# A compact 32x32 triangular inverse in a hybrid decoder trunk, with a scale moved from GpSimd to VectorE and an output product reordered

**Trace summary.** One profiled execution on the slowest core, in us unless ns is written; L12 is line 12 of the kernel. 1 busy time (PEld: TensorE's weight loads), 2 busy tenths in 40 slices (PEclk: granted clock), 3 DMA queues, 4 the chain that ended last, 5 costly groups with the idle time before them and its releaser, 6 DMA issues.

```text
span 806.5 us, 13892 instructions
## 1 busy us (share of the span) xinstructions
PE 795.7 (99%) x5418; PEld 686.4 (85%) x5418; DVE 567.3 (70%) x746; ACT 472.8 (59%) x1061; POOL 207.3 (26%) x200
## 2 busy tenths in 40 slices
PE   7999999999999999999999999999999999999998
PEld 6999888888888878888899998888888888788886
DVE  6678779877476586676665887887856744957763
ACT  6868576666474554354467777664856646443541
POOL 1254103225042022321023611411441500316100
PEclk9999999999999999999999999999999999999999
DMA  8666355535554335465565563545444443554551
GB/s 239 216 201 199 124 157 158 155 109 155 131 158 132 116 120 187 127 194 174 153 202 168 173 199 112 160 156 157 132 130 131 131 133 106 177 175 143 183 182 53
DMA packets 73047, 125.17 MB, mean 155 GB/s; under 512 B 9757, under 2 KB 17047, under 8 KB 72983
## 3 DMA queue, kind: packets, MB, share of 16 engines
q1 hardware_dynamic: 72560, 124.23, 50.6%
q10 hardware_dynamic: 423, 0.06, 0.1%
HBM read 122.16 MB, written 1.05 MB: 153 GB/s over the span
## 4 chain that ended last, share of the span: by engine, by line
PE 93%; DVE 3%; ACT 2%; DMA 1%; issue 0%; SPq 0%; ACTq 0%; DVEq 0%
PE bank L766 22%; PE bank L768 22%; PE bank L767 22%; PE bank L748 3%; PE bank L750 3%; PE bank L749 3%; PE bank L857 2%; DVE w_lo L1432 2%; PE bank L976 2%; PE bank L910 1%; PE bank L987 1%; PE bank L796 1%; PE bank L871 1%; PE bank L985 1%; PE bank L887 1%; PE bank L878 1%
## 5 line engine op out<-in xcount | busy, mean ns | idle before, releaser
L1432 DVE TENSOR_TENSOR w_lo<-raw,w_hi 128x1024 fp32r<-128x1024 f32 (+4 forms) x240 | 301.9, 1289 | 94.2 <-ACT w_hi L1112 92.2
L1112 ACT ACTIVATE w_hi<-raw 128x1024 fp32r<-128x1024 f32 (+4 forms) x239 | 235.0, 1018 | 83.9 <-PE bank L768 73.9
L766 PE MATMUL bank<-w_hi,hT 128*128 128x512 f32 (+2 forms) x704 | 277.7, 394 | 3.0 <-DVE z L1442 2.6
L768 PE MATMUL bank<-w_hi,hT 128*128 128x512 f32 (+2 forms) x704 | 270.9, 385 | 0.0
L767 PE MATMUL bank<-w_lo,hT 128*128 128x512 f32 (+2 forms) x704 | 270.7, 385 | 0.0
L766 PEld LDWEIGHTS bank<-w_hi,hT 128*128 128x128 f32 x704 | 132.8, 189 | 28.3 <-DVE z L1442 3.0
L768 PEld LDWEIGHTS bank<-w_hi,hT 128*128 128x128 f32 x704 | 132.7, 188 | 25.5
L767 PEld LDWEIGHTS bank<-w_lo,hT 128*128 128x128 f32 x704 | 133.0, 189 | 22.9
L1855 POOL TENSOR_TENSOR sm<-sm,tab 128x8 f32<-128x8 f32 (+3 forms) x46 | 59.4, 1291 | 186.0 <-ACT dn L1307 78.9
L1367 ACT ACTIVATE at<-at,sm 128x128 f32<-128x128 f32 (+1 forms) x64 | 29.6, 464 | 51.2 <-DVE sm L1699 29.5
L748 PE MATMUL bank<-hT,w_hi 128*128 128x256 f32 x192 | 54.9, 286 | 0.0
(11 more groups left out here) (227 smaller groups left out, 1034.5 us busy)
## 6 DMA issues: line engine op xcount, KB each, us to landing
raw<-in_w_in SPq DMA_DIRECT2D x168, 512.0 KB, 4.2
raw<-in_w_branch SPq DMA_DIRECT2D x24, 512.0 KB, 4.4
raw<-in_w_out SPq DMA_DIRECT2D x16, 512.0 KB, 3.4
raw<-in_w_in SPq DMA_DIRECT2D x8, 384.0 KB, 5.5
raw<-in_w_in SPq DMA_DIRECT2D x8, 320.0 KB, 4.5
raw<-in_mla_w_kv_b SPq DMA_DIRECT2D x8, 256.0 KB, 2.8
raw<-in_mla_w_q_b SPq DMA_DIRECT2D x4, 384.0 KB, 3.3
xs<-in_x SPq DMA_DIRECT2D x2, 512.0 KB, 5.8
```

What stands on the lines that cost most here:

```text
L766: mm(o, src[0][:, a, tok], hi[:, k, :], start=starts and p == k == 0, stop=False)
L768: last = mm(o, src[1][:, a, tok], hi[:, k, :], start=False, stop=ends(u, p) and k == k1 - k0 - 1)
L1112: av(view(w_hi, q % SPLIT, k1 - k0, n), view(raw, q % RAW, k1 - k0, n), ACT.Copy).then_inc(hi_done, 1)
L1432: tt(view(w_lo, q % SPLIT, k1 - k0, n), view(raw, q % RAW, k1 - k0, n), view(w_hi, q % SPLIT, k1 - k0, n).bitcast(F32), ALU.subtract).then ...
```

**Timings so far.**

| | before |
|---|---|
| median of 3 runs | 808.62 us (808.62 to 808.91) |
| the profiled execution | 808.66 us, span 806.5 us |
| TensorE (PE) busy | 795.7 us, 99% of the span, 5418 matmul instructions |
| weight loads (PEld) busy | 686.4 us, 85% |
| VectorE (DVE) busy | 567.3 us, 70% |
| ScalarE (ACT) busy | 472.8 us, 59% |
| GpSimd (POOL) busy | 207.3 us, 26% |
| granted TensorE clock | 1.0 (2.4 GHz) |
| chain of waits that ended last | PE 93%, DVE 3%, ACT 2%, DMA 1% |
| PE waiting, all of it named | 3.2 + 1.5 us for DMA at the start, 2.6 us for the eviction of z by DVE (2 times), 0.4 us for hT by DVE |

**Reference program.**

```python
def chunk_gated_delta_rule(q, k, v, g, beta):
    B, S, H, dk = q.shape
    dv = v.shape[-1]
    C = DN_CHUNK
    N = S // C

    def chunks(t):
        t = jnp.moveaxis(t, 2, 1)
        return t.reshape(B, H, N, C, *t.shape[3:])

    q, k, v, g, beta = (chunks(t) for t in (q, k, v, g, beta))
    gc = jnp.cumsum(g, axis=-1)
    idx = jnp.arange(C)
    incl = idx[:, None] >= idx[None, :]
    strict = idx[:, None] > idx[None, :]
    decay = jnp.exp(jnp.where(incl, gc[..., :, None] - gc[..., None, :], -jnp.inf))
    k_beta = k * beta[..., None]
    lower = jnp.where(strict, jnp.einsum('bhncd,bhnmd->bhncm', k_beta, k) * decay, 0.0)
    rhs = jnp.concatenate([v * beta[..., None], k_beta * jnp.exp(gc)[..., None]], axis=-1)
    sol = lax.linalg.triangular_solve(lower + jnp.eye(C, dtype=lower.dtype), rhs, left_side=True, lower=True)
    u, w = sol[..., :dv], sol[..., dv:]
    qk = jnp.einsum('bhncd,bhnmd->bhncm', q, k) * decay

    def step(state, inp):
        q_i, k_i, u_i, w_i, gc_i, qk_i = inp
        v_new = u_i - jnp.einsum('bhcd,bhde->bhce', w_i, state)
        o_i = (jnp.einsum('bhcd,bhde->bhce', q_i * jnp.exp(gc_i)[..., None], state)
               + jnp.einsum('bhcm,bhme->bhce', qk_i, v_new))
        g_last = gc_i[..., -1:]
        state = (state * jnp.exp(g_last)[..., None]
                 + jnp.einsum('bhcd,bhce->bhde', k_i * jnp.exp(g_last - gc_i)[..., None], v_new))
        return state, o_i

    xs = tuple(jnp.moveaxis(t, 2, 0) for t in (q, k, u, w, gc, qk))
    state0 = jnp.zeros((B, H, dk, dv), jnp.float32)
    _, o = lax.scan(step, state0, xs)
    o = jnp.moveaxis(o, 0, 2).reshape(B, H, S, dv)
    return jnp.moveaxis(o, 1, 2)

# dilated_branch: the three groups are summed with weights of their softmax denominators
    wts = jax.nn.softmax(jnp.stack(lses, axis=0), axis=0)
    o = jnp.sum(wts[..., None] * jnp.stack(outs, axis=0), axis=0)
```

**Change tried.**

1. Levels 1 to 16 of the inverse work on the 32x32 diagonal blocks alone. The two diagonal blocks of each 64x64 matrix are copied by ScalarE into a compact layout (dn_Uc), so 32 matrices of 32x32 lie four to a column block, and a block of products is 32 products, each on a 32x32 tile of its own row and column group (by_rows): 64 instructions where there were 32. The last level uses the off-diagonal 32x32 block (across): 16 products, once for X and once for TX. ScalarE copies the diagonal blocks back to the 64x64 layout (dn_wide); VectorE clears the empty quarter and writes the off-diagonal block.
2. VectorE's operations at a level shrink from 512 to 256 elements a partition for X, and the two subtractions of TX become one of 512; GpSimd's mask shrinks to 256, and its last one is gone. Both halves of TX now write one bank.
3. The scale of the third dilated output moves from GpSimd (d_out) to VectorE (in d_add), and the prep behind unit 41 now runs between d_add and d_out.
4. The quarter-array products of the delta rule's output for both token tiles come first (dn_oc), then the products with the states (dn_o).

```diff
-    put(24, ("ahead",), ("dn_kkE",), ("dn_qkE",))
+    put(24, ("ahead",), ("dn_kkE",), ("dn_Uc",), ("dn_qkE",))
     put(25, ("dn_M", 0))
 
     for s in range(len(LEVELS)):
         put(26 + 2 * s, ("dn_X", s))
-        put(27 + 2 * s, *([("dn_M", s + 1)] if s < len(LEVELS) - 1 else [("dn_kd",)]), *([("dn_T1",)] if s == 0 else []), ("dn_TX", s))
+        put(27 + 2 * s, *([("dn_M", s + 1)] if s < LAST else [("dn_kd",)] if s == LAST + 1 else []), *([("dn_T1",)] if s == 0 else []), ("dn_TX", s))
+    put(28 + 2 * LAST, ("dn_wide",))
...
-    put(46, ("dn_o", 0), ("dn_o", 1))
+    put(46, ("dn_oc",), ("dn_o", 0), ("dn_o", 1))
...
+    put(41, ("d_add",), ("ahead",), ("d_out",))
...
-        return [3, 2] if 0 < a[0] < len(LEVELS) - 1 else [3]
+        return [3]
...
+        def compact(i, j, k, n=1):
+
+            a = i * NT * W + j * NT * H * CH + k * NT * H * SUB
+            return dn[:, a:a + n * NT * H * SUB].rearrange("p (b c) -> p b c", c=SUB)
+
+        d_Dt, X = chunked(0, 0), compact(0, 1, 0)
+        d_Us, d_Uc = compact(1, 0, 0), compact(1, 0, 1)
+        d_T, d_Tt, d_both = compact(1, 1, 0), compact(1, 1, 1), compact(1, 1, 0, 2)
         d_U, Aqk = chunked(2, 0), chunked(2, 1)
         d_TT = chunked(3, 0)
+        U_n, TT_n = (v.rearrange("p t h c -> p (t h) c") for v in (d_U, d_TT))
         wT, vnew = dnbuf(1), dnbuf(5)
         wT_c = wT.rearrange("p t (h c i) -> p (t h) c i", h=H, c=2)
+
+        def half_rows(c, i):
+
+            return slice(c * CH + i * SUB, c * CH + (i + 1) * SUB)
...
+            def by_rows(b, k, product):
+
+                for n in range(NT * H):
+                    for q in range(P // SUB):
+                        r = slice(q * SUB, (q + 1) * SUB)
+                        last = product(ps[b][r, (k * NT * H + n) * SUB:(k * NT * H + n + 1) * SUB], n, r)
+                return last
+
+            def across(b, product):
+
+                for n in range(NT * H):
+                    for c in range(2):
+                        lo, hi = half_rows(c, 0), half_rows(c, 1)
+                        last = product(ps[b][:, n * SUB:(n + 1) * SUB], n, lo, hi)
+                return last
+
             def dn_X(step, layer):
                 s = step[1]
-                pe.wait_ge(*after("gpsimd", ("dn_M", s), layer))
+                b = banks(step)[0]
+                if s <= LAST:
+                    pe.wait_ge(*after("gpsimd", ("dn_M", s), layer))
                 if layer == s == 0:
                     pe.wait_ge(start["tab_loaded"], 16)
                 if s == 1:
                     pe.wait_ge(*after("vector", ("dn_T1",), layer))
                 elif s > 1:
-                    pe.wait_ge(*taken(("dn_TX", s - 1), layer, 0))
-                blocks(step, layer, 0, lambda o, t, h, c, r: mm(o, d_Us[r, t, h, :], const("ident_c")[r, :] if s == 0 else d_T[r, t, h, :],
-                                                                start=True, stop=True))
+                    pe.wait_ge(*taken(("dn_TX", s - 1), layer))
+                pe.wait_ge(*free(step, layer))
+                if s > LAST:
+                    last = across(b, lambda o, n, lo, hi: mm(o[hi, :], U_n[lo, n, SUB:CH], d_T[lo, n, :], start=True, stop=True))
+                else:
+                    last = by_rows(b, 0, lambda o, n, r: mm(o, d_Us[r, n, :], const("ident_c")[r, :] if s == 0 else d_T[r, n, :], start=True, stop=True))
+                last.then_inc(bank_full[b], 1)
 
             def dn_TX(step, layer):
                 s = step[1]
+                b = banks(step)[0]
                 pe.wait_ge(*taken(("dn_X", s), layer))
                 if s > 0:
-                    pe.wait_ge(*taken(("dn_TX", s - 1), layer, int(s > 1)))
-                if len(banks(step)) == 2:
-                    blocks(step, layer, 0, lambda o, t, h, c, r: mm(o, d_TT[r, t, h, :], X[r, t, h, :], start=True, stop=True))
-                blocks(step, layer, len(banks(step)) - 1,
-                       lambda o, t, h, c, r: mm(o, X[r, t, h, :], const("ident_c")[r, :] if s == 0 else d_TT[r, t, h, :], start=True, stop=True))
+                    pe.wait_ge(*taken(("dn_TX", s - 1), layer))
+                pe.wait_ge(*free(step, layer))
+                if s > LAST:
+                    last = across(b, lambda o, n, lo, hi: mm(o[lo, :], X[hi, n, :], d_Tt[hi, n, :], start=True, stop=True))
+                elif s == 0:
+                    last = by_rows(b, 0, lambda o, n, r: mm(o, X[r, n, :], const("ident_c")[r, :], start=True, stop=True))
+                else:
+                    by_rows(b, 0, lambda o, n, r: mm(o, d_Tt[r, n, :], X[r, n, :], start=True, stop=True))
+                    last = by_rows(b, 1, lambda o, n, r: mm(o, X[r, n, :], d_Tt[r, n, :], start=True, stop=True))
+                last.then_inc(bank_full[b], 1)
 
             def dn_u(step, layer):
                 t = step[1]
                 wait_taken(step, layer, ("dn_bT", 2, t))
-                pe.wait_ge(*taken(("dn_TX", len(LEVELS) - 1), layer))
+                pe.wait_ge(*taken(("dn_TX", LAST + 1), layer))
+                pe.wait_ge(*after("scalar", ("dn_wide",), layer))
+                pe.wait_ge(*after("vector", ("dn_wide",), layer))
...
+            def dn_oc(step, layer):
+
+                for t in range(NT):
+                    made = ("dn_o", t)
+                    wait_taken(made, layer, ("dn_ws", 2 * t + 1), ("tr", "qg", t), ("dn_qk",))
+                    pe.wait_ge(*free(made, layer))
+                    b = banks(made)[0]
+                    for h in range(H):
+                        for c in range(2):
+                            r = slice(c * CH, (c + 1) * CH)
+                            mm(ps[b][r, h * P:(h + 1) * P], Aqk[r, t, h, :], hd(vnew, t, h)[r, :], start=h == 0, stop=False, skip_group_check=True)
+
             def dn_o(step, layer):
                 t = step[1]
-                wait_taken(step, layer, ("dn_ws", 2 * t + 1), ("tr", "qg", t), ("dn_qk",))
                 if layer == t == 0:
                     pe.wait_ge(start["zeros"], 1)
-
-                pe.wait_ge(*free(step, layer))
                 b = banks(step)[0]
                 o = [ps[b][:, h * P:(h + 1) * P] for h in range(H)]
-                for h in range(H):
-                    for c in range(2):
-                        r = slice(c * CH, (c + 1) * CH)
-                        mm(o[h][r, :], Aqk[r, t, h, :], hd(vnew, t, h)[r, :], start=h == 0, stop=False, skip_group_check=True)
...
+            def dn_Uc(step, layer):
+
+                act.wait_ge(*taken(("dn_kk",), layer))
+                for c in range(2):
+                    for i in range(2):
+                        r = half_rows(c, i)
+                        last = act.copy(d_Uc[r], U_n[r, :, i * SUB:(i + 1) * SUB])
+                last.then_inc(part("scalar", step), 1)
+
+            def dn_wide(step, layer):
+
+                act.wait_ge(*taken(("dn_TX", LAST), layer))
+                for c in range(2):
+                    for i in range(2):
+                        r = half_rows(c, i)
+                        last = act.copy(TT_n[r, :, i * SUB:(i + 1) * SUB], d_Tt[r])
+                last.then_inc(part("scalar", step), 1)
+
             def dn_kd(step, layer):
 
-                act.wait_ge(*after("gpsimd", ("dn_M", len(LEVELS) - 1), layer))
+                act.wait_ge(*full(("dn_X", LAST + 1), layer))
...
-                tt(X, chunk_bank(b), per_chunk(brk), ALU.mult).then_inc(bank_free[b], 1)
+                factor = per_head(brk.rearrange("p t h -> p (t h)"), SUB, NT * H)
+                if step[1] <= LAST:
+                    last = tt(X, small_bank(b), factor, ALU.mult)
+                else:
+                    for c in range(2):
+                        r = half_rows(c, 1)
+                        last = tt(X[r], small_bank(b)[r], factor[r], ALU.mult)
+                last.then_inc(bank_free[b], 1)
+
+            def small_bank(b, n=1):
+
+                return ps[b][:, 0:n * NT * H * SUB].rearrange("p (b c) -> p b c", c=SUB)
+
+            def over_small():
+
+                return const("ident_c").unsqueeze(1).broadcast_to([P, NT * H, SUB])
 
             def dn_T1(step, layer):
                 dve.wait_ge(*taken(("dn_X", 0), layer))
-                tt(flat_heads(d_T), over_blocks(const("ident_c")), flat_heads(X), ALU.subtract).then_inc(part("vector", step), 1)
+                tt(d_T, over_small(), X, ALU.subtract).then_inc(part("vector", step), 1)
 
             def dn_TX(step, layer):
                 s = step[1]
+                b = banks(step)[0]
+                dve.wait_ge(*full(step, layer))
                 if s == 0:
-                    dve.wait_ge(*full(step, layer))
-                    b = banks(step)[0]
-                    tt(flat_heads(d_TT), over_blocks(const("ident_c")), flat_heads(chunk_bank(b)), ALU.subtract).then_inc(bank_free[b], 1)
-                    return
-                for i, dst in enumerate((d_T, d_TT) if len(banks(step)) == 2 else (d_TT,)):
```

(65 more changed lines are left out.)

**Outcome.** New time over old: 0.9828, so faster.

The changed kernel took 794.78 us (794.21 to 795.01) against 808.62 us before: a ratio of 0.9828, interval 0.9813 to 0.9843, or 13.8 us less. The kernel is 1.7% faster, clear of the noise, inside the range given and 1.7 us under the forecast.

What follows compares the result with a forecast made beforehand. TensorE was taken as the bound; 9.4 us from the inverse, 2.6 from the wait for z and 0.3 from the output reorder sum to 12.3 us saved, so 796.3 us; predicted 796.5 us, range 789 to 808 us.

Steps and rivals of the forecast that it cites:

- The bound: Whole kernel: TensorE, busy 99% of the span, sets the time; smaller operations of VectorE, GpSimd and ScalarE count only through stalls.
- Twice the instructions, less time: Inverse blocks, 64 instructions for 32: spacing falls with columns and row groups; at 10 ns likeliest, 9.4 us saved in all.
- The way in which it would have been slower: Inverse: instructions cannot follow faster than 28.4 ns, 448 more a layer add 25.4 us, about 831 us; slower had chance 0.14.
- The proportional estimate of 7.1 ns: Inverse: spacing halved by columns and again by twice the row groups; a block takes 0.57 us, a layer 9.1 us.
- The wait for z: Unit 41: with the scale on VectorE behind z's eviction, TensorE's 1.30 us wait goes, 2.6 us over both layers.
- ScalarE's copies: Inverse: ScalarE's new copies fit in its idle time, with weights prepared four pieces ahead; no cost counted.
- The output order: Delta rule's output products: the reorder was counted as 0.3 us saved.

**Why the prediction was right, and which terms were off.**

The forecast was 796.5 us (the sum, 12.3 us saved, gave 796.3); 794.78 us were measured, 13.8 us less than the 808.62 us before. The main cause is TensorE's stream in the inverse: it shrank by 12.6 us over both layers, from 33.4 to 20.7. Only the change of the small blocks does that: the old inverse with all other parts of the change took 804.96 us.

**The bound.** TensorE was taken as the bound, so that only its stream and its stalls count. That held: it is busy 99% of the span before and after. VectorE was busy 10.8 us less and GpSimd 13.1 us less, and no wait of TensorE before the change names one of their operations in the inverse.

**Twice the instructions, less time.** The step was that the spacing of instructions falls with the columns and with the number of row groups. It held. A block of 64 instructions on 32x32 tiles takes 0.68 us from its first start to the next group where 32 instructions on 64x64 quarters took 1.08. With the same products over two groups at a time it takes 1.04 us, with one group at a time 1.84 us. Both factors stand in the starts. Before, two instructions in the same 64-row group started 58 to 59 ns apart; with half the columns it is 31 to 32 ns where one 32-row group works alone, and 34 to 36 ns where four share the time. Narrowing by itself is almost eaten up by the doubled number of instructions (1.04 us against 1.08, two groups in turn each), and the gain comes from four groups working side by side. In all these orders a product's row group is also its column group, so no run tells which of the two counts.

The way in which it would have been slower, a spacing that cannot fall under 28.4 ns, did not occur. The trace before already spoke against it: 28.4 ns was a mean, and the starts there lay 6 to 7 ns (to the other row group) and 51 to 52 ns apart in turn.

**The size of that term was too small.** The prediction took 10 ns an instruction and 0.76 us a block of 64, 9.4 us saved; 12.6 us were measured. The spacing was 8.9 ns (0.56 us from the first start of a block to the last, over 63), and a single block took 0.69 us on average. The larger part is elsewhere: eight times in the run two blocks of 64 follow each other, the two halves of a correction (TX), and these run into each other without a gap, 1.25 us on average instead of twice 0.76. That is 2.2 of the 3.2 us. The proportional estimate of 7.1 ns, beside which the 10 ns was a hedge, would have given 14.8 us, so the measured saving lies between the two. On packed products the page "TensorE: Matmul & The Clock Gate" of the Trainium skill (The mechanism) says that weight loads overlap matmuls in flight only where the row group differs, and that tiles start about 4 ns apart. The trace shows such an overlap (the 64 weight loads of a block take 0.64 us beside its matmuls), and for the second 6 to 7 ns at the head of a block. The same page of the Trainium skill (Wait — 56ns, not 53.3ns?) gives about 25 ns as the least distance of two starts; 64 instructions would then take 1.6 us (an estimate), and the trace shows 0.68, so this holds at most within a row group here.

**The wait for z.** The step was that GpSimd's scale of the third dilated output slows VectorE's preps (the splitting of weights), that z, a unit's result that VectorE evicts, comes late for it, and that 2.6 us come back. It held, at 3.1 us of TensorE's stream. With the scale alone put back on GpSimd, the two preps took 4.90 us again instead of 3.20, TensorE waited 1.29 us in each layer, and the kernel took 797.15 us. With the old inverse kept and the other parts of the change made, the wait was gone all the same. VectorE's added scale of 1.2 us cost TensorE nothing, since it lies behind the eviction of z.

**ScalarE's copies were said to fit in its idle time.** This step failed for one of the two copies. ScalarE's share is only 60%, but its operations ran in the order in which the kernel lists them: the copy of the diagonal blocks into the compact layout waited 1.90 us for VectorE, and evictions that TensorE needed stood behind it. That cost 1.55 us of small waits on TensorE, and with the copy moved behind the next unit they were gone and the kernel took 792.75 us. No wait of TensorE names the copy back to the 64x64 layout.

That the sum came out within 1.7 us is partly luck: the inverse gave 3.2 us and the wait for z 0.5 us more than forecast, and against it stood 1.6 us of small waits and 0.8 us at the start of the profiled run, which the prediction did not have.

**The output order.** 0.3 us were put down for it; the products take 4.01 us a layer instead of 4.15, 0.29 us in all. This was read from the traces alone; no run took this part alone.

**What to carry to other kernels.**

Small products here paid by the number of row groups that stand side by side in the issue order, more than by their size: order the products so that neighbours lie in different row groups, and expect little from halving the block unless the number of groups doubles with it (64 instructions took 0.68 us with four groups in turn and 1.04 with two; 32 of double width took 1.08). When a mean spacing is the bound of a forecast, look at the single starts behind it. An idle share is not enough to place a new operation on an engine that works through a fixed list; look at what it would wait for and at what stands behind it, and put it where its input is already there. An operation on GpSimd, busy 26% of the span here, can still cost TensorE time through the VectorE work that it delays (3.1 us over both layers).

**What the runs showed of the hardware.**

- Products are recorded as starting out of program order where neighbours lie in different row groups. In the changed kernel all of line L1028 (one half of a TX) stands ahead of L1029 (the other half), and yet L1029's first instruction starts at 196.68 us between the last ones of L1028; with one row group at a time the next group's first starts lie beside the last four of the group before.
- Within one row group float32 instructions started 58 to 59 ns apart with 64 columns and 31 to 32 ns apart with 32; between two row groups 6 to 7 ns was seen with both widths. With four groups of 32 in turn the mean was 8.9 ns.
- TensorE at work in one 32-row group at a time, for blocks of 3.5 us, was followed by stretches at 1.2 GHz, seven in the one execution, which cost 10.6 us outside the inverse; with two or four groups in turn the clock stayed at 2.4 GHz.
- A VectorE prep that started while a GpSimd operation was at work ended some 1.1 us after that operation (293.25 after 292.18, 296.09 after 295.02, 288.68 after 287.60). So the two preps took 4.90 us beside two GpSimd operations of 4.8 us together, 3.20 us where the second was gone, and 2.36 us with GpSimd idle.
